# Memory attention: the key norm's squares summed by TensorE, and the query norm's sums placed over five pieces of the lane

## The chip, the cores and the metric

The kernel runs on one core of a Trainium2 chip. The metric is the device time of one execution in microseconds, the median of several runs. The engines named here are TensorE (PE, matrix multiply), VectorE (DVE), ScalarE (ACT) and the queue that issues weight loads (SP).

## The reference, cut to what matters

The program is two stacks of transformer blocks on 512 tokens of width 1024. Each of the first stack's two layers has an attention from the 512 tokens to 256 memory tokens, with 4 heads of width 256:

```python
def _rms(x, g):
    xf = x.astype(jnp.float32)
    y = xf * lax.rsqrt(jnp.mean(xf * xf, axis=-1, keepdims=True) + EPS)
    return (y * g.astype(jnp.float32)).astype(x.dtype)

def _memory_cross_attention(h, mem_h, w_q, w_kv, q_norm_g, k_norm_g, w_o):
    q = _rms(_split_heads(h @ w_q, XA_HEADS), q_norm_g)
    mk, mv = _split_cols(mem_h @ w_kv, (XA_HEADS * XA_HD, XA_HEADS * XA_HD))
    mk = _rms(_split_heads(mk, XA_HEADS), k_norm_g)
    mv = _split_heads(mv, XA_HEADS)
    logits = jnp.einsum('bhqd,bhkd->bhqk', q, mk).astype(jnp.float32) * (XA_HD ** -0.5)
    ...
```

What matters is the norm of queries and of keys: for each token and head the squares of 256 features are summed.

## The kernel before, in words

Features lie on the partitions, so a head of 256 features is two tiles of 128 partitions, 512 columns wide for queries and 256 for keys. `head_norm` (line 1960) norms four heads. ACT squares both tiles of a head (line 2015) into a buffer that holds two heads, so that the third head's squares wait for the first head's sum. DVE adds the two tiles of squares (line 2055, the pair). TensorE multiplies the result with a matrix of ones (line 1995), which sums over the partitions and gives the sum on all of them. When all four sums stand in banks 0 to 3, ACT takes Ln and Exp of all four (lines 2024 and 2027 or 2029) to get the factor, and DVE multiplies the eight tiles by factor and gain (line 2060).

Every projection is done in three multiplies per weight tile (lines 355 to 357): weights are loaded raw, ACT casts them to a high part (`hi_until`, line 302), DVE subtracts to get the low part (`lo_until`, line 314), each chunk in two halves. TensorE waits for the low part of a chunk. There are two buffers for split chunks, so the cast of a chunk waits until TensorE has used the chunk two before it; a raw buffer is loaded again when the low part is done.

`memory_attention` (line 3041) projects the queries, and then runs two more projections as a lane (`Lane`, line 422): work whose instructions are dealt out in steps between the instructions of the norms, on each of the three engines. The lane's position is a mark. The key projection is marks 0 to 8 (four chunks, two groups of 24 multiplies each), the value projection marks 8 to 12 (four chunks, one mark each). On TensorE the lane moves in quarters of a mark. On ACT and DVE it moves by whole chunks: for the keys to marks 2, 4, 6 and 8, for the values to 8, 9, 10 and 11. A step to a target runs until the mark isn't below the target (`Lane.to`). Each engine's queue holds these instructions in exactly that written order.

`lane.all_to(2)` runs the lane to mark 2. Then `lane.span` gives the marks over which the next norm deals out the lane (`Kernel.share`): in the query norm a quarter of the span passes before each sum on TensorE, behind each head's squares on ACT, and before each pair on DVE. On ACT and DVE the step to mark 4 contains the split of the third key chunk, the step to 6 that of the fourth, the step to 8 that of the first value chunk, the step to 9 that of the second. DVE's steps also take finished key groups out of their banks (line 858). `lane.all_to(9)` runs all engines to mark 9. The key norm then has a span of 9 to 12 with a `pace`: TensorE goes to mark 10 and does its four sums in a row, ACT goes on to 10.5 behind its squares, DVE to 10.5 behind its pairs. Behind the key norm the lane ends, and the scores follow (line 3080).

Of the kernel before, what the change touches and what calls it, by code (L numbers as in the profile page):

```python
# [381 lines left out]
def stage_sems(k, stage, *names, counts=None):  # L382

    lane = "main" if counts is None else "lane"
    lanes = ["main"] if k.lane else ["main", "lane"]
    k.entry = {}
    for x in lanes:
        for e, mark in k.latest[x].items():
            k.entry.setdefault(e, []).append(mark)
    k.loads, k.begun = [x for x in k.loads if len(x[1]) < 4] + k.begun, []  # L390
    out = []
    for name in names:
        engine, what = name.split(":")
        key = f"{stage}_{what}" if engine == "dma" else f"{engine}_{what}"
        if lane == "lane":
            key += "_2"
        if key not in k.signals:
            k.signals[key] = Signal(k, engine, key, lane)
        x = k.signals[key]
        x.base = x.held if counts else x.total  # L400
        if counts:
            assert what in counts, what
            x.held += counts[what]
            x = Window(x)
        out.append(x)
    return out
# [991 lines left out]
class Turn:  # L1398
# [56 lines left out]
    def ready(self):  # L1455
        return {(g, self.part): self.s_lo(g + 1) for g in range(KD)}
# [501 lines left out]


def head_norm(k, name, heads, w, dim, gain, scale_log=None, center=False, gate=None, sq=None, rr=None, ready=None,  # L1960
              gate_ready=None, pace=None, base=0, gated=False):

    nh = len(heads)
    s_mean, s_centered, s_sq, s_pair, s_sums, s_rr, s_dve_chain, s_gated, s_done = stage_sems(
        k, name, "pe:mean", "dve:centered", "act:sq", "dve:pair", "pe:sums", "act:rr", "dve:dve_chain", "act:gated", "dve:done")
    block = k.block
    per = len(heads[0])  # L1970
    bank = lambda h: k.ps[:, base + h % 4, 0:w]
    mbank = bank
    sqt = lambda h, i: sq[:, (h % 2) * per + i, 0:w]

    @block.tensor
    def _(pe):
        if not ready:
            k.share("pe", 0.25)
            k.join(pe, "pe", "dve", "act", "pool")
        if center:  # L1980
            for h in range(nh):
                for i, x in enumerate(heads[h]):
                    ins = pe.matmul(mbank(h), k.ones[:], x, start=i == 0, stop=i == per - 1)
                ins.then_inc(*s_mean.up(1))
        for h in range(nh):
            if not pace:
                k.share("pe", (h + 1) / nh)
            elif h % 4 == 0:
                k.share("pe", pace["pe"][h // 4])
            if ready and h < 4:  # L1990
                k.wait_bank(pe, base + h)
            elif h >= 4 and h % 4 == 0:
                pe.wait_ge(*s_rr(2 * (h // 4) - 1))
            pe.wait_ge(*(s_pair(h + 1) if per == 2 else s_sq(h + 1)))
            pe.matmul(bank(h), k.ones[:], sqt(h, 0), start=True, stop=True).then_inc(*s_sums.up(1))
        k.share("pe", 1)

    @block.scalar
    def _(act):
        if ready:  # L2000
            k.join(act, "pe")
        else:
            k.join(act, "pe", "dve", "act", "pool")
        if center:
            k.share("act", 0.3)
        for n4 in range(nh // 4):
            for h in range(4 * n4, 4 * n4 + 4):
                if center:
                    act.wait_ge(*s_centered(h + 1))
                for mark in ready(h) if ready else ():  # L2010
                    act.wait_ge(*mark)
                if h >= 2:
                    act.wait_ge(*s_sums(h - 1))
                for i in range(per):
                    act.activation(sqt(h, i), heads[h][i], ACT.Square).then_inc(*s_sq.up(1))
                if not pace:
                    k.share("act", (h + 1) / nh)
            if pace:
                k.share("act", pace["act"][n4])
            if ready and n4:  # L2020
                k.join(act, "dve")
            act.wait_ge(*s_sums(4 * n4 + 4))
            r = rr(n4)[:, :, 0:w]
            act.activation(r, k.ps[:, base:base + 4, 0:w], ACT.Ln, scale=1.0 / dim, bias=k.eps[:, 0:1]).then_inc(*s_rr.up(1))
            act.wait_ge(*s_rr(2 * n4 + 1))
            if scale_log is None:
                act.activation(r, r, ACT.Exp, scale=-0.5).then_inc(*s_rr.up(1))
            else:
                act.activation(r, r, ACT.Exp, scale=-0.5, bias=scale_log).then_inc(*s_rr.up(1))
        if gate and not gated:  # L2030
            k.share("act", 1)
            for mark in gate_ready or ():
                act.wait_ge(*mark)
            for h in range(nh):
                act.activation(gate(h), gate(h), ACT.Silu).then_inc(*s_gated.up(1))

    @block.vector
    def _(dve):
        k.join(dve, "pe", "dve", "act", "pool")
        link = Chain(dve, s_dve_chain)  # L2040
        if center:
            k.share("dve", 0.3)
            for h in range(nh):
                dve.wait_ge(*s_mean(h + 1))
                x = heads[h][0]
                dve.scalar_tensor_tensor(x, mbank(h), -1.0 / dim, x, ALU.mult, ALU.add).then_inc(*s_centered.up(1))
            dve.wait_ge(*s_centered(nh))
        for h in range(nh):
            if h % 4 == 0:
                if per == 2:  # L2050
                    for x in range(h, h + 4):
                        if not pace:
                            k.share("dve", (x + 1) / nh)
                        dve.wait_ge(*s_sq(2 * x + 2))
                        dve.tensor_tensor(sqt(x, 0), sqt(x, 0), sqt(x, 1), ALU.add).then_inc(*s_pair.up(1))
                k.share("dve", pace["dve"][h // 4] if pace else (h + 4) / nh)
                dve.wait_ge(*s_rr(2 * (h // 4) + 2))
            for i in range(per):
                x = heads[h][i]
                ins = dve.scalar_tensor_tensor(x, x, gain(h, i), rr(h // 4)[:, h % 4, 0:w], ALU.mult, ALU.mult)  # L2060
                if gate:
                    link(ins)
                else:
                    ins.then_inc(*s_done.up(1))
        k.share("dve", 1)
        if gate:
            for h in range(nh):
                for i in range(per):
                    x = heads[h][i]
                    if not gated:  # L2070
                        dve.wait_ge(*s_gated(h + 1))
                    dve.tensor_tensor(x, x, gate(h), ALU.mult).then_inc(*s_done.up(1))
    if ready:
        for b in range(4):
            k.bank_free[base + b] = s_rr(2 * (nh // 4) - 1)
    return [s_done(per * (h + 1)) for h in range(nh)]
# [964 lines left out]
def memory_attention(k, W, l):  # L3041
# [14 lines left out]
    if l == 0:  # L3056
        bias_rows(k, row[0:HEADS8, 0:640], row[0:N_BUCKETS, 640:], picked)
    lane = Lane(k)
    k_ready = project_feature(k, f"xak{l}", W[f"xa_k{l}"], D, lambda m, a, b: mk[:, m, a - SEQ:b - SEQ], (SEQ, ALL),
                              lane=lane, banks=(4, 5, 6, 7), rows=(lambda a, b: side_scale[:, a - SEQ:b - SEQ], memory))  # L3060
# [1 line left out]
                  list(range(TX, TALL)), lane=lane, banks=(4, 5, 6, 7), scaled=memory)  # L3062
    heads = [range(2 * h, 2 * h + 2) for h in range(4)]
    lane.all_to(2)
    lane.span = (2, 8.9)
    head_norm(k, f"xaqn{l}", [[q[:, m] for m in h] for h in heads], SEQ, SIDE,
              lambda h, i: k.col(f"xaq{l}", i), scale_log=k.eps[:, 1:2], sq=sq, rr=lambda n: rr,
              ready=lambda h: sum((q_ready(m) for m in heads[h]), []))
    lane.all_to(9)
    lane.span = (9, 12)  # L3070
    scaled = head_norm(k, f"xakn{l}", [[mk[:, m] for m in h] for h in heads], SIDE, SIDE,
              lambda h, i: k.col(f"xak{l}", i), sq=sq, rr=lambda n: rr2,
              ready=lambda h: sum((k_ready(m) for m in heads[h]), []),
              pace={"pe": [1 / 3], "act": [0.5], "dve": [0.5]})
    lane.end()
    units = [(h, it) for h in range(4) for it in range(TX)]

# [226 lines left out]
def odd_mixer(k, W):  # L3304
# [25 lines left out]
    lane.all_to(1)  # L3330
    lane.span = (1, 8.9)
    head_norm(k, "odqn", [[q[:, h]] for h in range(8)], SEQ, P, lambda h, i: k.col("odq"),
              scale_log=k.eps[:, 2:3], sq=L, rr=lambda n: rr[:, 4 * n:4 * n + 4],
              ready=lambda h: q_marks[h])
# [776 lines left out]
```

## Time and profile before

| | us |
|---|---|
| median of 3 runs | 3410.22 (3409.18 to 3412.68) |
| profiled execution | 3406.68 |
| its span, first to last instruction | 3404.6 |
| PE busy | 3228.1 |
| DVE busy | 1540.3 |
| ACT busy | 1140.1 |

Busy time is the time in which an engine had an instruction in work; matmuls overlap their neighbours, so a busy PE may still be at less than full rate. The mean granted clock of TensorE was 0.984 of full.

### The profile page before, as it was taken

What the parts mean: (1) busy time and instruction counts of PE and PEld (TensorE: products, weight loads), DVE (VectorE), ACT (ScalarE), POOL (GpSimd) and SP (SyncE); (2) the same over time, 40 slices, a digit from 0 to 9 for tenths busy, and PEclk for the clock granted to TensorE, in tenths of its full rate; (3) what the DMA queues carried; (4) which work ended last, traced back from release to release, by engine and by line L of the source; (5) the groups of instructions that cost most, each with busy time, mean ns of one, the idle gap of its engine ahead of it and who ended that gap; (6) DMA issues with size and microseconds to landing.
All of it is one profiled execution on the core that took longest, in us unless ns stands there. A gap on an engine that the chain in (4) does not pass through costs nothing. (4 is left out here: it accounts for less than half of the span.)

```text
span 3404.6 us, 40977 instructions
## 1 busy us (share of the span) xinstructions
PE 3228.1 (95%) x17376; PEld 2638.2 (77%) x17376; DVE 1540.3 (45%) x2145; ACT 1140.1 (33%) x1706; POOL 1.2 (0%) x6
## 2 busy tenths in 40 slices
PE   8889999999998898999998987999999999989998
PEld 6767788888776787888887865788888777578886
DVE  5746546554434564555423355622223454442333
ACT  4315443222325444322234235431112443342222
POOL 0000000000000000000000000000000000000000
PEclk9999999999999999999999999999999999999999
DMA  4212326772331131677322400322222342033332
GB/s 144 65 57 88 112 70 179 186 194 91 95 106 50 38 112 63 173 185 186 112 87 68 93 13 5 122 64 70 65 62 99 100 139 88 1 112 99 98 106 75
DMA packets 418149, 329.53 MB, mean 97 GB/s; under 512 B 23464, under 2 KB 358888, under 8 KB 417712
## 3 DMA queue, kind: packets, MB, share of 16 engines
q1 hardware_dynamic: 401872, 317.66, 31.4%
q10 hardware_dynamic: 16096, 9.26, 1.1%
q8 instruction: 138, 2.26, 0.3%
q14 instruction: 43, 0.35, 0.0%
HBM read 324.74 MB, written 2.15 MB: 96 GB/s over the span
## 5 line engine op out<-in xcount | busy, mean ns | idle before, releaser
L314 DVE TENSOR_TENSOR w_lo<-raw,w_hi 128x1024 fp32r<-128x1024 f32 (+1 forms) x494 | 570.0, 1196 | 771.8 <-ACT w_hi L302 766.3
L302 ACT CAST w_hi<-raw 128x1024 fp32r<-128x1024 f32 (+1 forms) x494 | 483.1, 1028 | 997.6 <-PE ps L357 737.1
L355 PE MATMUL ps<-slots,w_hi 128*128 128x512 f32 (+1 forms) x1680 | 660.9, 393 | 28.5 <-DVE w_lo L314 15.9
L357 PE MATMUL ps<-slots,w_lo 128*128 128x512 f32 (+1 forms) x1680 | 643.2, 383 | 0.0
L356 PE MATMUL ps<-slots,w_hi 128*128 128x512 f32 (+1 forms) x1680 | 642.5, 382 | 0.0
L355 PEld LDWEIGHTS ps<-slots,w_hi 128*128 128x128 f32 x1680 | 317.3, 189 | 102.1 <-issue 23.8
L356 PEld LDWEIGHTS ps<-slots,w_hi 128*128 128x128 f32 x1680 | 317.5, 189 | 64.4 <-issue 6.1
L357 PEld LDWEIGHTS ps<-slots,w_lo 128*128 128x128 f32 x1680 | 317.0, 189 | 62.3
L355 PE MATMUL ps<-hT_hi,w_hi 128*128 128x512 f32 (+2 forms) x992 | 341.7, 344 | 4.0 <-ACT arena L1053 1.8
L356 PE MATMUL ps<-hT_lo,w_hi 128*128 128x512 f32 (+2 forms) x992 | 336.8, 339 | 0.0
L357 PE MATMUL ps<-hT_hi,w_lo 128*128 128x512 f32 (+2 forms) x992 | 336.5, 339 | 0.0
L3972 DVE TENSOR_TENSOR arena<-arena,ps 128x512 f32<-128x512 f32 (+1 forms) x66 | 39.5, 599 | 433.6 <-ACT arena L3952 433.6
L355 PE MATMUL ps<-w_hi,hT_hi 128*128 128x512 f32 x536 | 214.3, 400 | 12.6 <-DVE w_lo L314 5.7
L355 PEld LDWEIGHTS ps<-hT_hi,w_hi 128*128 128x128 f32 (+1 forms) x992 | 187.3, 189 | 31.2 <-issue 8.3
L356 PE MATMUL ps<-w_lo,hT_hi 128*128 128x512 f32 x536 | 209.6, 391 | 0.0
L357 PE MATMUL ps<-w_hi,hT_lo 128*128 128x512 f32 x536 | 209.4, 391 | 0.0
L356 PEld LDWEIGHTS ps<-hT_lo,w_hi 128*128 128x128 f32 (+1 forms) x992 | 187.4, 189 | 22.0 <-issue 1.5
L357 PEld LDWEIGHTS ps<-hT_hi,w_lo 128*128 128x128 f32 (+1 forms) x992 | 187.1, 189 | 21.5
L3952 ACT ACTIVATE arena<-ps 128x512 f32<-128x512 f32 (+1 forms) x66 | 34.7, 526 | 471.0 <-PE ps L357 470.9
L355 PE MATMUL ps<-xT_hi,w_hi 128*128 128x512 f32 x352 | 138.6, 394 | 7.9 <-DVE w_lo L314 4.0
L356 PE MATMUL ps<-xT_lo,w_hi 128*128 128x512 f32 x352 | 138.0, 392 | 0.0
L357 PE MATMUL ps<-xT_hi,w_lo 128*128 128x512 f32 x352 | 137.9, 392 | 0.0
(404 smaller groups left out, 4295.8 us busy)
## 6 DMA issues: line engine op xcount, KB each, us to landing
scratch_sb<-in_ada_w SPq DMA_DIRECT2D x96, 512.0 KB, 6.5
raw<-in_ffn_w_in SPq DMA_DIRECT2D x88, 512.0 KB, 7.2
raw<-in_ffn_w_down SPq DMA_DIRECT2D x30, 1024.0 KB, 5.1
raw<-in_ffn_w_gate SPq DMA_DIRECT2D x44, 512.0 KB, 4.0
raw<-in_ffn_w_up SPq DMA_DIRECT2D x44, 512.0 KB, 5.3
raw<-in_ffn_w_out SPq DMA_DIRECT2D x20, 1024.0 KB, 5.1
raw<-in_ev_w_in SPq DMA_DIRECT2D x16, 1024.0 KB, 5.4
raw<-in_xa_w_kv SPq DMA_DIRECT2D x16, 1024.0 KB, 5.3
```

The lines of the kernel that those rows point to most:

```text
L302: act.copy(self.split_chunk(c)[0][:, half], self.raw_chunk(c)[:, half]).then_inc(self.split_hi, 1)
L314: ins = dve.tensor_tensor(lo[:, half], self.raw_chunk(c)[:, half], hi[:, half].bitcast(F32), ALU.subtract)
L355: pe.matmul(out, w[0], x[0], start=first, stop=False)
L356: pe.matmul(out, w[0], x[1], start=False, stop=False)
L357: return pe.matmul(out, w[1], x[0], start=False, stop=last)
L3952: act.activation(sil[:, m % 2, span(part)], gate_of(m, part), ACT.Silu).then_inc(*s_silu.up(1))
L3972: dve.tensor_tensor(act_t[:, m, span(part)], sil[:, m % 2, span(part)], up_of(m, part), ALU.mult).then_inc(*s_product.up(1))
```

## The change

`head_norm` gets an argument `paired`, true by default. Where a head has two tiles and `paired` is false, DVE adds nothing: TensorE multiplies both tiles of squares with the ones and accumulates them in one bank, and waits for both squares. The key norm of the memory attention is called so. The query norm keeps its pairs, and its span of lane marks becomes 2 to 6.9 where it was 2 to 8.9. The step to mark 9 behind it stays. Both layers' memory attentions are changed, and no other norm.

```diff
@@ head_norm
-              gate_ready=None, pace=None, base=0, gated=False):
+              gate_ready=None, pace=None, base=0, gated=False, paired=True):
...
     per = len(heads[0])
+    paired = paired and per == 2
...
-            pe.wait_ge(*(s_pair(h + 1) if per == 2 else s_sq(h + 1)))
-            pe.matmul(bank(h), k.ones[:], sqt(h, 0), start=True, stop=True).then_inc(*s_sums.up(1))
+            pe.wait_ge(*(s_pair(h + 1) if paired else s_sq(per * (h + 1))))
+            parts = 1 if paired else per
+            for i in range(parts):
+                ins = pe.matmul(bank(h), k.ones[:], sqt(h, i), start=i == 0, stop=i == parts - 1)
+            ins.then_inc(*s_sums.up(1))
...
-                if per == 2:
+                if paired:
@@ memory_attention
     lane.all_to(2)
-    lane.span = (2, 8.9)
+    lane.span = (2, 6.9)
...
-              pace={"pe": [1 / 3], "act": [0.5], "dve": [0.5]})
+              pace={"pe": [1 / 3], "act": [0.5], "dve": [0.5]}, paired=False)
```

## Rows read from the trace of the kernel before

**Rows 1.** The page, share of the span by engine.

```profile
PE 3228.1 (95%) x17376; PEld 2638.2 (77%) x17376; DVE 1540.3 (45%) x2145; ACT 1140.1 (33%) x1706; POOL 1.2 (0%) x6
```

**Rows 2.** Waits of PE, first and second memory attention: us in total, times, longest.

```profile
PE ps L1995 <- DVE arena L2055: 7.8, 4, 6.0
...
PE ps L1995 <- DVE arena L2055: 7.2, 3, 6.0
```

**Rows 3.** PE in order of time, first attention: start, duration, line, operation, [idle before].

```profile
391.61 1.10 PE L1995 MATMUL ps<-arena,ones_sb 128*128 128x512 f32 x2 [0.55 <-DVE arena L2055]
...
392.66 0.28 PE L356 MATMUL ps<-slots,w_hi 128*128 128x256 f32 x1
392.78 0.28 PE L357 MATMUL ps<-slots,w_lo 128*128 128x256 f32 x1
...
397.70 1.10 PE L1995 MATMUL ps<-arena,ones_sb 128*128 128x512 f32 x2
...
404.51 1.10 PE L1995 MATMUL ps<-arena,ones_sb 128*128 128x512 f32 x2 [0.69 <-DVE arena L2055]
...
407.59 0.40 PE L355 MATMUL ps<-w_hi,slots 128*128 128x512 f32 x1
...
413.06 1.02 PE L1995 MATMUL ps<-arena,ones_sb 128*128 128x512 f32 x2
...
425.50 2.04 PE L1995 MATMUL ps<-arena,ones_sb 128*128 128x256 f32 x4 [5.96 <-DVE arena L2055]
...
431.77 0.80 PE L355 MATMUL ps<-w_hi,slots 128*128 128x512 f32 x1 [1.59 <-DVE w_lo L314]
...
444.32 1.89 PE L3080 MATMUL ps<-arena 128*128 128x256 f32 x8
```

**Rows 4.** DVE in order of time, first attention.

```profile
394.59 2.36 DVE L314 TENSOR_TENSOR w_lo<-raw,w_hi 128x1024 fp32r<-128x1024 f32 x2 [0.71 <-ACT w_hi L302]
396.87 0.68 DVE L2055 TENSOR_TENSOR arena<-arena 128x512 f32<-128x512 f32 x1
...
419.45 5.39 DVE L2060 SCALAR_TENSOR_TENSOR arena<-arena,cols 128x512 f32<-128x512 f32 x8 [7.55 <-ACT arena L2029]
424.93 0.76 DVE L2055 TENSOR_TENSOR arena<-arena 128x256 f32<-128x256 f32 x2
```

**Rows 5.** ACT in order of time, first attention.

```profile
387.42 2.00 ACT L302 CAST w_hi<-raw 128x1024 fp32r<-128x1024 f32 x2 [3.24 <-DMA raw<-in_xa_w_kv]
...
393.51 2.00 ACT L302 CAST w_hi<-raw 128x1024 fp32r<-128x1024 f32 x2 [3.04 <-PE ps L357]
...
414.12 1.97 ACT L2024 ACTIVATE arena<-ps,eps_sb 128x2048 f32<-128x2048 f32 x1 [2.98 <-PE ps L1995]
...
426.81 1.58 ACT L2015 ACTIVATE arena<-arena 128x256 f32<-128x256 f32 x4 [6.17 <-PE ps L1995]
```

**Rows 6.** Stretches: busy of PE, PEld, DVE, ACT, POOL; clock; DMA share; GB/s.

```profile
419.50:425.50 6.00, 0.04 (x1) 0.03 (x1) 5.91 (x10) 1.14 (x4) 0.00 (x0) 0.95 0.00 0
425.50:427.50 2.00, 2.00 (x4) 1.14 (x4) 0.19 (x1) 0.69 (x2) 0.00 (x0) 0.50 0.00 0
...
1877.50:1881.00 3.50, 3.50 (x17) 2.90 (x16) 0.62 (x1) 3.31 (x6) 0.00 (x0) 1.00 0.00 0
...
2083.81:2087.22 3.41, 3.11 (x28) 2.88 (x28) 1.25 (x4) 0.07 (x1) 0.00 (x0) 0.51 0.00 0
```

**Rows 7.** PE in order of time, two waits in later stages.

```profile
1876.96 0.47 PE L355 MATMUL ps<-hT_hi,w_hi 128*128 128x512 f32 x1 [1.76 <-ACT arena L1053]
...
2084.11 2.83 PE L2411 MATMUL ps<-scratch_sb,arena 128*64 128x128 f32 x24 [1.77 <-DVE arena L2459]
```

**Rows 8.** ACT and PE in order of time, second attention.

```profile
1252.60 2.00 ACT L302 CAST w_hi<-raw 128x1024 fp32r<-128x1024 f32 x2 [2.70 <-PE ps L357]
...
1297.47 0.80 PE L355 MATMUL ps<-w_hi,slots 128*128 128x512 f32 x1 [1.59 <-DVE w_lo L314]
...
1310.63 1.67 PE L3080 MATMUL ps<-arena 128*128 128x256 f32 x7
```

## The prediction, made before the changed kernel ran

> **What bounds the kernel now.** I read the waits of TensorE (PE) first, then its instructions in order of time around the changed lines, then VectorE (DVE) and ScalarE (ACT) over the same stretch, and last the granted clock. TensorE is the engine that bounds the whole kernel [rows 1], so the change is worth what it does to TensorE's idle time in the two memory attentions. There the only long wait is the sums' wait for DVE's pair additions: 7.8 us in the first attention and 7.2 us in the second, 6.0 us of each in one piece [rows 2]. That piece is the first key sum.
>
> The reader is to see this order in the first attention [rows 3]: query sums at 391.61, 397.70, 404.51 and 413.06, with lane work between them; key sums at 425.50 after 5.96 us idle; the third value piece at 431.77; scores at 444.32. I call a unit of the lane a piece. Pieces 1 to 8 are key projections, 24 multiplies of 256 columns at 0.12 us each (392.66 to 392.78), 2.88 us; pieces 9 to 12 are values, 24 multiplies of 512, 5.47 us (407.59 to 413.06). A query sum costs 0.93 us (391.61 to 392.66 is 1.05, less one multiply).
>
> **Where the steps land after the change.** The lane stands at mark 2 when the query norm begins. With the span ending at 6.9 the four sums come at marks 3.225, 4.45, 5.675 and 6.9, on TensorE rounded up to the next quarter: 3.25, 4.5, 5.75 and 7 (before: 3.75, 5.5, 7.25, 9). DVE and ACT advance in whole chunks, marks 4, 6, 8. Before, their fourth step (8.9) ran to mark 9 and so contained the split of the second value chunk, which TensorE needs at piece 9. Now the fourth step (6.9) ends at mark 8. That split moves into the later step to mark 9: on ACT behind Ln and Exp, on DVE behind the eight multiplies of the query norm.
>
> **Early sums, part by part.** When TensorE finishes a key chunk, ACT may cast the next one, DVE subtracts, and only then adds the pair: piece 4 ended at 391.61 + 0.93 + 0.25 x 2.88 = 393.26, the cast began at 393.51, the subtraction 394.59, the pair 396.87, the sum at 397.70 [rows 3 to 5]. So a sum can run no earlier than 4.45 us after the boundary behind which its chunk stands. Before, sum 1 stood 1.5 pieces behind it (4.32 us, almost enough) and sum 2 1.25 pieces behind (3.60, a wait of 0.85). Now:
> - Sum 0: still 391.61, since its pair waits for a cast that a weight load released at 387.42 [rows 5]. TensorE had come to 3.75 at 390.90 (391.61, less 0.55 idle and the 0.16 by which one multiply overlaps the next) and comes to 3.25 at 389.46, so it waits 2.15.
> - Piece 4 ends at 391.61 + 0.93 + 0.75 x 2.88 = 394.70. Sum 1 at + 4.45 = 399.15; TensorE was there at 396.14, a wait of 3.0.
> - Sum 2 at 399.15 + 0.93 + 1.25 x 2.88 = 403.68, no wait (DVE adds this pair without a chunk in between).
> - Piece 6 ends at 403.68 + 0.93 + 0.72 = 405.33; sum 3 at + 4.45 = 409.78; TensorE was there at 408.21, a wait of 1.6.
>
> The last query sum is thus 3.28 us earlier than before, not two pieces earlier: the new waits eat the rest.
>
> **The moved split.** From sum 3 to the first query multiply took 419.45 - 413.06 = 6.39 us (Ln at 414.12, table loads, Exp), and the eight took 5.39 [rows 4, 5]. Now 409.78 + 6.39 = 416.17, and they end at 421.56. Behind them stand two take-outs (0.76 for two operations of that size [rows 4]) and the subtraction, 2.36 with 0.08 overlapped: done about 424.55, TensorE starts piece 10 (the second value chunk) at 424.6. It has come to mark 9 at 409.78 + 0.93 + 2.88 + 5.47 = 419.06. Wait: 5.5 us, where before the 5.96 us stood one piece later. ACT's cast of that chunk (416.1 to 418.1) is hidden behind DVE. Then 5.47 us of work: 430.1.
>
> **The clock.** In the old wait the granted clock fell from full (2.4 GHz) to half (1.2 GHz): 0.95 over the wait, 0.50 right after it [rows 6]. The price after the restart at 431.77 is (444.32 - 431.77) - 2 x 5.47 = 1.6 us, in the second attention (1310.63 - 1297.47) - 10.94 = 2.2 us [rows 3, 8]. The new 5.5 us wait is as long, so I charge it again: mark 10 at 431.7.
>
> **Key sums by the array.** Removed from DVE: 4 additions of 128x256, 0.4 us each, none of them next to TensorE's work any more. Added on TensorE: 4 matmuls. At half clock the old first key sum cost 1.31 us until ACT could square the third head (425.50 to 426.81); two matmuls at full clock take what one took at half, so again 1.31. The second head's two sums end 0.12 us after ACT would have wanted them. Then, as before, ACT squares two heads, casts the next value chunk and DVE subtracts: 426.81 to 431.77, 4.96 us. Together 6.4 us against 6.27 before: nothing is won, because the chain sum, square, cast, subtraction is not the pair additions' chain. What the unpaired sums do win is that they need not wait for the query multiplies; but these are already over, since the moved split waited for them. Restart at 431.7 + 6.4 = 438.1, plus 10.94: scores at 449.0, against 444.32. That is +4.7.
>
> In the restart's last 2.5 us TensorE is idle again. Two waits of the same length elsewhere, 1.76 and 1.77 us [rows 7], went both ways: behind one the clock stayed at 1.00, behind the other it was 0.51 [rows 6]. Price 0 or 1.6 us, per attention; I take it once of two, since I can't place it better.
>
> The Trainium skill (TensorE: Matmul & The Clock Gate, "HAM oscillation — how this bites in real kernels") says that an idle gap which lasts long enough puts the clock back to half and that the work after it pays. By that rule alone a short second wait would be free, and the total would lie 1.6 us lower than what I forecast; the trace agrees for the long waits and is silent for a wait of this length after the sums.
>
> **Second attention.** Same instructions. Its third key chunk was released by TensorE and not by a load (1252.60 against 387.42 + 865.7 = 1253.1, 865.7 being the distance of the two attentions by their restarts, 1297.47 - 431.77 [rows 3, 5, 8]: 0.5 us less to wait at sum 0), while its scores before stood 0.6 later from the dearer clock (1310.63 - 865.7 = 444.9). With the same clock price after: 449.0 + 0.6 - 0.5 = 449.1, so +4.2.
>
> **Sum.** 4.7 + 4.2 + 1.6 = +10.5 us on the profiled execution's 3406.68, that is 3417.2. Nothing downstream gives it back: attention starts with the scores, the key multiplies end before them (the key Ln and Exp run beside two value pieces), and what follows is a TensorE-bound chain. The median of the runs shown is 3410.22, 3.5 above the profiled one, so the predicted median is 3420.7.
>
> **Rivals.**
> - A, the forecast: 3420.7. Chance 0.70.
> - B, faster. One mechanism: if DVE's split of the second value chunk still stood ahead of the eight multiplies, TensorE would reach mark 10 without the long wait, at the old 419.5; key squares are ready at 420.0, the third and fourth head's at 422.9, the next cast at 424.9, the subtraction 427.2: restart 427.3 instead of 431.77, 4.5 us less, and up to 1.6 more if the clock stays. Twice that is -9 to -12, so 3399 to 3401. For it: [rows 2] show exactly this wait and the new sums do remove it. It decides on whether DVE's fourth step ends at mark 8 or 9. Against it: 6.9 is below 8, and DVE stops at the first mark not below its target. Chance 0.13.
> - C, the two halves cancel. The early waits (6.75 against 1.7 us before) are shorter than worked out, or the new long wait doesn't cost the clock (-1.6 and -2.2) and the second wait is free: 10.5 - 3.8 - 1.6 = +5, 3415. Chance 0.15, with small shifts both ways around it.
> - D, the change doesn't do what it says: the key sums stay hidden and the spread moves nothing, since the lane's total work is the same: 3410. Chance 0.02.
>
> **Range and chances.** Within 0.2% (6.8 us) is about what a measurement of this kernel can't tell from no change. The lower bound of the range is C without its luck, +4 (3414); the upper takes the second clock price in both attentions and one more of them, +14 (3424.5). A gives slower almost always, C mostly within: faster 0.13, same 0.14, slower 0.73.
>
> **What would show it.** In the profile after: query sums at about 391.6, 399.2, 403.7, 409.8; the first wait for the split of the value chunk (w_lo) of some 5.5 us near 419; no wait of the key sums for DVE; scores near 449 and 1315. Wrong if DVE's w_lo for that chunk ends before the eight multiplies begin, if the key sums start before 425, or if the waits at sums 0, 1 and 3 don't appear.

## The result: slower, by more than the range allowed

| | median, us | runs |
|---|---|---|
| before | 3411.48 (3409.18 to 3414.36) | 5 |
| after | 3425.27 (3424.04 to 3431.03) | 5 |

The ratio is 1.0045, with a 95% interval of 1.0032 to 1.0059: 13.8 us between the medians, where 10.5 had been worked out, and the time lies 0.8 us above the range's upper end of 3424.5. The profiled execution after has a span of 3423.5 us.

The waits of PE after, first and second attention (us in total, times, longest), answer to [rows 2]:

```profile
PE ps L355 <- DVE w_lo L314: 7.6, 2, 5.4
PE ps L1998 <- DVE arena L2059: 6.1, 3, 2.8
...
PE ps L1998 <- DVE arena L2059: 4.9, 3, 2.8
```

The first row came out word for word the same in the second attention. The wait of 6.0 us for a pair addition is gone. In its place TensorE waits 5.4 us for the low part of a weight chunk, and the query sums wait three times, up to 2.8 us, instead of once or twice for at most 0.7 us each.

PE in order of time, first attention, after, against [rows 3] (L1998 is the sum, L3084 the scores):

```profile
390.88 1.10 PE L1998 MATMUL ps<-arena,ones_sb 128*128 128x512 f32 x2 [1.81 <-DVE arena L2059]
398.40 1.10 PE L1998 MATMUL ps<-arena,ones_sb 128*128 128x512 f32 x2 [2.84 <-DVE arena L2059]
402.92 1.02 PE L1998 MATMUL ps<-arena,ones_sb 128*128 128x512 f32 x2
408.93 1.10 PE L1998 MATMUL ps<-arena,ones_sb 128*128 128x512 f32 x2 [1.41 <-DVE arena L2059]
423.77 0.80 PE L355 MATMUL ps<-w_hi,slots 128*128 128x512 f32 x1 [5.41 <-DVE w_lo L314]
431.27 3.97 PE L1998 MATMUL ps<-arena,ones_sb 128*128 128x256 f32 x16
437.48 0.50 PE L355 MATMUL ps<-w_hi,slots 128*128 128x512 f32 x1 [2.24 <-DVE w_lo L314]
450.09 1.89 PE L3084 MATMUL ps<-arena 128*128 128x256 f32 x8
```

The eight matmuls of the key sums run in one go (two records each), with no wait. DVE, after, against [rows 4] shows what stands where:

```profile
415.39 5.39 DVE L2064 SCALAR_TENSOR_TENSOR arena<-arena,cols 128x512 f32<-128x512 f32 x8 [6.61 <-ACT arena L2033]
420.70 0.75 DVE L858 TENSOR_TENSOR arena<-ps,arena 128x256 f32<-128x256 f32 x2
421.37 2.35 DVE L314 TENSOR_TENSOR w_lo<-raw,w_hi 128x1024 fp32r<-128x1024 f32 x2
435.06 2.36 DVE L314 TENSOR_TENSOR w_lo<-raw,w_hi 128x1024 fp32r<-128x1024 f32 x2 [11.34 <-ACT w_hi L302]
```

The subtraction for the second value chunk (421.37) stands behind the eight multiplies (415.39 to 420.78), DVE having been idle 6.61 us in front of them, and TensorE starts at 423.77, when it ends. ACT, after, against [rows 5]: the next squares wait for the first key sum, and the cast of the third value chunk stands behind them.

```profile
415.27 1.98 ACT L302 CAST w_hi<-raw 128x1024 fp32r<-128x1024 f32 x2
417.15 1.33 ACT L2019 ACTIVATE arena<-arena 128x256 f32<-128x256 f32 x4
432.41 1.58 ACT L2019 ACTIVATE arena<-arena 128x256 f32<-128x256 f32 x4 [13.93 <-PE ps L1998]
433.90 1.98 ACT L302 CAST w_hi<-raw 128x1024 fp32r<-128x1024 f32 x2
```

### The profile page after: what moved, and what is told of

Same layout as the page of the kernel before. It is cut to its first block and busy times, and to the rows that moved or that the text cites. A ratio compares the mean times of both kernels' runs of the same rounds, so it can differ in the third digit from the quotient of the medians.

```text
span 3423.5 us, 41001 instructions
## 1 busy us (share of the span) xinstructions
PE 3238.0 (95%) x17392; PEld 2646.0 (77%) x17392; DVE 1536.5 (45%) x2137; ACT 1140.3 (33%) x1706; POOL 1.2 (0%) x6
## 5 line engine op out<-in xcount | busy, mean ns | idle before, releaser
L356 PEld LDWEIGHTS ps<-slots,w_hi 128*128 128x128 f32 x1680 | 317.9, 189 | 65.2 <-issue 6.7
```

The lines of the kernel that those rows point to most:

```text
L356: pe.matmul(out, w[0], x[1], start=False, stop=False)
```

## Where the time went: by stretches

The two profiles can be laid side by side by an instruction that both have. I take DVE's last query take-out, 512 columns wide, as the start of an attention's stretch, and the first scores as its end. Its rows, before in both attentions and then after in both, there with three rows of PE in the second attention (the sum behind the longest early wait, the restart behind the key sums, the scores):

```profile
378.94 0.69 DVE L858 TENSOR_TENSOR arena<-ps,scale 128x512 f32<-128x512 f32 x1 [4.75 <-PE ps L357]
...
1246.79 0.69 DVE L858 TENSOR_TENSOR arena<-ps,scale 128x512 f32<-128x512 f32 x1 [4.75 <-PE ps L357]
```

```profile
378.38 0.69 DVE L858 TENSOR_TENSOR arena<-ps,scale 128x512 f32<-128x512 f32 x1 [4.75 <-PE ps L357]
...
1252.43 0.69 DVE L858 TENSOR_TENSOR arena<-ps,scale 128x512 f32<-128x512 f32 x1 [4.75 <-PE ps L357]
...
1269.95 1.10 PE L1998 MATMUL ps<-arena,ones_sb 128*128 128x512 f32 x2 [2.84 <-DVE arena L2059]
...
1310.92 0.50 PE L355 MATMUL ps<-w_hi,slots 128*128 128x512 f32 x1 [2.23 <-DVE w_lo L314]
...
1323.58 1.24 PE L3084 MATMUL ps<-arena 128*128 128x256 f32 x5
```

So the first stretch was 444.32 - 378.94 = 65.4 us before and 450.09 - 378.38 = 71.7 after; the second 63.8 before (to 1310.63, in [rows 8]) and 71.2 after. The stretch behind the second scores is 2094.0 us before and 2099.9 after. The table holds every run of this study, in us. "Behind" is the time from the second scores to the end of the span. "Half" is the part of it at the half clock, without the last 9 to 13 us, in which the clock is at half in every trace. The last column takes the median of before that was read together with each kernel (3410.85 to 3412.28).

| kernel | attention 1 | attention 2 | behind | half | median less before's |
|---|---|---|---|---|---|
| before | 65.4 | 63.8 | 2094.0 | 51 | |
| before_again_a | 65.6 | 64.1 | 2100.4 | 68 | |
| before_again_b | 65.2 | 63.9 | 2097.7 | 54 | |
| after | 71.7 | 71.2 | 2099.9 | 58 | +13.8 |
| e1_unpaired_only | 60.7 | 57.3 | 2099.1 | 61 | -8.0 |
| e2_span_only | 74.6 | 69.6 | 2098.1 | 61 | +15.0 |
| e3_span_7_9 | 73.0 | 70.7 | 2102.6 | 65 | +21.9 |
| e4_span_8_1 | 65.6 | 62.4 | 2101.1 | 65 | +2.0 |
| e5_splits_ahead | 56.7 | 54.9 | 2105.4 | 75 | -11.2 |
| e5_again | 56.6 | 54.8 | 2102.5 | 65 | |
| e6_filled_waits | 70.5 | 67.2 | 2098.4 | 54 | +12.2 |
| e7_split_before_ln | 64.9 | 61.5 | 2102.5 | 61 | -1.3 |
| e8_cast_between | 56.1 | 54.2 | 2106.2 | 78 | -10.2 |
| e9_filled_early_too | 67.7 | 65.6 | 2098.8 | 68 | +5.3 |

The two attentions together are 13.6 us longer after, close to the 13.8 between the medians. The two profiled executions themselves differ by 18.9 us of span: the stretch behind adds 5.9 us, and the part ahead of the first attention takes 0.6 off. The attentions repeat within 0.4 us in three profiles of the kernel before; the stretch behind them doesn't, and the profile on which the prediction rests was the shortest of the three there. Of the changed kernel there is one profile.

## The experiments

The first four undo parts, or move the span's end across one mark. A ratio is taken over all runs of both kernels and isn't the quotient of the two medians; the two differ by up to 0.0007.

**e1_unpaired_only** keeps the key norm's change and leaves the span:

```diff
-    lane.span = (2, 6.9)
+    lane.span = (2, 8.9)
```

> The key norm's sums by the array, and the query norm's span left at 2 to 8.9. Theory T (the place of the split of the second value chunk decides, the array is innocent): DVE's fourth step still ends at mark 9, so the split stays ahead of the eight query multiplies; TensorE reaches mark 10 at about 419.4, begins the key sums about 420.1, restarts at 427.3 instead of 431.77. 4.5 us less per attention, up to 1.6 more each if the clock stays: 9 to 12 us faster than the kernel before. Rival R1 (the array's doubled sums cost what the change lost): 8 more matmuls of 256 columns at 0.2 to 0.4 us on TensorE's path plus a longer chain to the third head's squares, 2 to 7 us slower than before.

Measured: 3402.89 us against 3410.85, ratio 0.9975 (0.9966 to 0.9984). PE in the first attention, the key sums and the restart behind them:

```profile
419.45 4.05 PE L1998 MATMUL ps<-arena,ones_sb 128*128 128x256 f32 x16 [0.64 <-ACT arena L2019]
426.63 0.50 PE L355 MATMUL ps<-w_hi,slots 128*128 128x512 f32 x1 [3.13 <-DVE w_lo L314]
```

The key sums start at 419.45, worked out 420.1, and the restart is at 426.63 where 427.3 less the 0.3 us by which this execution was earlier (its take-out at 378.61) had been worked out. The array's doubled sums are innocent; alone they gain. The attentions gain 4.7 and 6.5 us, together inside the 9 to 12 expected; the median gains 8.0, which is 1 us short of it. Behind the wait of 3.1 us the clock went to half for 3.4 us in the first attention and stayed at full in the second, which is most of the difference between the two gains. R1 falls.

**e2_span_only** is the other half:

```diff
-              pace={"pe": [1 / 3], "act": [0.5], "dve": [0.5]}, paired=False)
+              pace={"pe": [1 / 3], "act": [0.5], "dve": [0.5]})
```

> The span of 2 to 6.9, and the key norm's pairs still added by DVE. T: everything that lost time is in the span: some 13 us slower than before, as the changed kernel, at most 0.3 us per attention better because the first key sum is one matmul shorter. R1: no slower than before by more than 5 us, since the array does nothing new.

Measured: 3425.81 us, ratio 1.0043 (1.0031 to 1.0056). The whole loss is in the span. With the span at 6.9 the unpaired sums gain nothing that can be measured (3425.27 and 3425.81), where they gained 8 us with the span at 8.9: TensorE already waits for the moved split, until DVE is through with the query multiplies, so there is no wait left for them to take away.

**e3_span_7_9** and **e4_span_8_1** differ by 0.2 of a mark:

```diff
-    lane.span = (2, 6.9)
+    lane.span = (2, 7.9)
```

```diff
-    lane.span = (2, 6.9)
+    lane.span = (2, 8.1)
```

> As the changed kernel, with the span 2 to 7.9: DVE's fourth step ends at mark 8, the split of the second value chunk stays behind the multiplies, and the fourth query sum comes at mark 8 instead of 7, so the multiplies end about 2 us later. T: waits 1.6 at sum 1 and 3.0 at sum 2, then 8.4 us for the split; 16 to 19 us slower than the kernel before, 3 more than the changed kernel. Rival R2 (the early places of the sums cost, the split is hidden or cheap): between the kernel before and the changed one, 5 to 8 us slower than before.

> As the changed kernel, with the span 2 to 8.1: only 0.2 of a mark more than 7.9, but DVE's fourth step now ends at mark 9 and the split stands ahead of the multiplies. T: waits 0.85, 2.3 and 3.1 us at sums 1, 2 and 3, no wait at mark 9, restart behind the key sums at about 430.9; 0 to 5 us faster than the kernel before, and 15 to 20 us faster than the span of 7.9. R2: within 2 us of the span of 7.9.

Measured: 3432.74 us, ratio 1.0061 (1.0049 to 1.0074), and 3412.82, ratio 1.0003 (0.9995 to 1.0012). The 0.2 marks are worth 19.9 us, where 15 to 20 were expected. e4 itself is 2.0 us slower than before, with an interval that holds no change, where 0 to 5 us faster had been expected; its attentions are 1.2 us shorter together. First e3, then e4, DVE in order of time:

```profile
420.30 5.39 DVE L2064 SCALAR_TENSOR_TENSOR arena<-arena,cols 128x512 f32<-128x512 f32 x8 [11.17 <-ACT arena L2033]
...
426.27 2.35 DVE L314 TENSOR_TENSOR w_lo<-raw,w_hi 128x1024 fp32r<-128x1024 f32 x2
```

```profile
412.21 2.36 DVE L314 TENSOR_TENSOR w_lo<-raw,w_hi 128x1024 fp32r<-128x1024 f32 x2 [0.72 <-ACT w_hi L302]
...
422.73 5.39 DVE L2064 SCALAR_TENSOR_TENSOR arena<-arena,cols 128x512 f32<-128x512 f32 x8 [7.55 <-ACT arena L2033]
```

In e3 DVE was idle 11.17 us and then did the multiplies first; TensorE waited 8.3 us for the chunk. In e4 the split is in front. e3's median is 3 us above what was expected at most, and its profile doesn't show why: the attentions are only 14.5 us longer than before (16 worked out at the least; the clock stayed at full behind the early waits), and the rest lies in stretches that scatter.

**e7_split_before_ln** keeps all of the change and its early sums, and moves only the step to mark 9 in front of Ln on ACT and in front of the multiplies on DVE:

```diff
+            if ahead:
+                k.lane.to("act", ahead)
             act.wait_ge(*s_sums(4 * n4 + 4))
...
+                if ahead:
+                    k.lane.to("dve", ahead)
                 dve.wait_ge(*s_rr(2 * (h // 4) + 2))
...
-              ready=lambda h: sum((q_ready(m) for m in heads[h]), []))
+              ready=lambda h: sum((q_ready(m) for m in heads[h]), []), ahead=9)
```

> The changed kernel (span 2 to 6.9, sums at the same early marks) with one thing undone: ACT's and DVE's step to mark 9, which holds the split of the second value chunk, stands before Ln and before the eight multiplies. T: no wait at mark 9, key sums at about 424.5, restart at 430.7: 0 to 5 us faster than the kernel before and 13 to 18 faster than the changed one, though the early waits of 6.7 us per attention are still there. R2 (the early places of the sums cost): still 5 us or more slower than before.

Measured: 3410.26 us, ratio 0.9997 (0.9988 to 1.0005), some 15 us under the changed kernel. The last query sum and the key sums:

```profile
411.71 1.10 PE L1998 MATMUL ps<-arena,ones_sb 128*128 128x512 f32 x2 [1.41 <-DVE arena L2061]
...
426.43 3.98 PE L1998 MATMUL ps<-arena,ones_sb 128*128 128x256 f32 x16
```

The early waits are still there, and R2 in its form (5 us or more slower than before) falls. But they aren't free. From e1 to the changed kernel the median goes from -8.0 to +13.8, and of these 21.8 us the place of one split makes 15. The rest is between e7 and e1, which both have the split in front: 6.7 us of median, 8.4 us of attention time (126.4 and 118.0). The key sums of e7 start 2 us later than the 424.5 worked out, because the clock was at half behind the early wait for sum 1 (6.8 us of it in the first attention, 3.4 in the second). e7's Ln also stands behind a cast and a table load, so that not all of the 8.4 is the early waits'.

**e6_filled_waits** and **e9_filled_early_too** measure the clock, the term of my sum that was too small. TensorE multiplies a constant into columns that hold nothing at the time, while it waits:

```diff
+        def idle_work(n):
+            for x in range(n):
+                ins = pe.matmul(k.ps[:, base + 3, 256:512], k.ident, k.perms[:, 0:256], start=True, stop=True)
+            return ins
...
+                if early and h == 1:
+                    k.wait_bank(pe, base + 3)
+                    idle_work(early)
...
+                if fill:
+                    for b in range(4):
+                        k.wait_bank(pe, base + b)
+                    idle_work(fill[0])
                 k.share("pe", pace["pe"][h // 4])
...
+            if fill and h == nh - 1:
+                ins = idle_work(fill[1])
             ins.then_inc(*s_sums.up(1))
...
+              pace={"pe": [1 / 3], "act": [0.5], "dve": [0.5]}, paired=False, fill=(12, 5))
```

(`early` is 6 in e9 and absent in e6.)

> The changed kernel with idle work added on TensorE: 12 matmuls of a constant into unused columns of bank 3 while it waits at mark 9, and 5 behind the key sums before the restart. They compute nothing that is used. They should end before the waits end, so that only the granted clock changes. T: the waits' price is the clock, 2.0 and 1.7 us in the first attention and 2.4 and 1.7 in the second (time of the value pieces behind each wait against 5.47 per piece): 6 to 8 us faster than the changed kernel. Rival R3: the pieces behind a wait are slow for another reason (their chunks come late, the array is refilled), or the fillers come too late to help: within 2 us of the changed kernel.

> As e6_filled_waits, with 6 idle matmuls more in front of the second query sum, where TensorE waits 2.8 us. T (the clock is what my sum left out): no half clock in either attention; from the last query projection's take-out to the scores 68.0 us in the first and 65.3 in the second, where the changed kernel has 71.7 and 71.2, and e6 70.5 and 67.3 with a half clock behind that wait; the median 7 to 10 us under the changed kernel's. Rival R4: the clock behind the early wait falls by chance of phase and costs nothing on the path: the two stretches as in e6.

Measured: e6 3423.78 us (3415.84 to 3429.29), ratio 1.0029 (1.0018 to 1.0041); e9 3417.59, ratio 1.0012 (1.0003 to 1.0021). e9 in order of time, PE (L1980 is the idle work), and then its clock over both attentions:

```profile
419.23 5.34 PE L1980 MATMUL ps<-perms_sb 128*128 128x256 f32 x24
...
424.79 0.50 PE L355 MATMUL ps<-w_hi,slots 128*128 128x512 f32 x1 [0.22 <-DVE w_lo L314]
```

```profile
380.00:448.00 68.00, 64.74 (x364) 54.66 (x363) 35.05 (x49) 34.81 (x42) 0.00 (x0) 1.00 0.38 125
1245.00:1318.00 73.00, 70.44 (x392) 59.99 (x391) 35.27 (x48) 35.04 (x42) 0.00 (x0) 1.00 0.35 116
```

The clock never falls in these stretches, while DVE's multiplies and the split behind them stand nearly where they did (36.5 and 42.4 us behind the take-out, 37.0 and 43.0 in the changed kernel). The two attentions take 67.7 and 65.6 us (68.0 and 65.3 expected) instead of 71.7 and 71.2. The median is 7.7 us under the changed kernel's, or 8.5 by the distances from before, inside the 7 to 10 expected. R4 falls: the clock behind the early wait was on the path. e6 missed: its attentions were 5.2 us shorter than the changed kernel's, its median 1.5 us lower where 6 to 8 were expected. By the median alone R3 would stand; the shorter attentions, and e9, speak against it. Its profile has half clock behind the unfilled 2.8 us wait in both attentions, and 4.6 us more between the attentions. There 17 us ran at half clock, where the other profiles have 7 to 14 (10 in the changed kernel's); 6.8 us more at half can cost 3.4 us at most, and the rest has no known cause. Its runs scatter over 13 us.

**e5_splits_ahead** and **e8_cast_between** follow from this: if the order of DVE's queue decides, put the splits in front and the sums where they don't stand in the way. e5, against the changed kernel, beside e7's two insertions:

```diff
-    lane.span = (2, 6.9)
+    lane.span = (2, 8.9)
...
-              ready=lambda h: sum((q_ready(m) for m in heads[h]), []))
+              ready=lambda h: sum((q_ready(m) for m in heads[h]), []), ahead=10)
     lane.all_to(9)
+    @k.block.scalar
+    def _(act):
+        lane.to("act", 11)
+    @k.block.vector
+    def _(dve):
+        lane.to("dve", 11)
...
-              pace={"pe": [1 / 3], "act": [0.5], "dve": [0.5]}, paired=False)
+              pace={"pe": [2 / 3], "act": [0.5], "dve": [0.5]}, paired=False)
```

In e8 ACT's insertion stands between Ln and Exp.

> A version to beat both. Unpaired key sums and the span 2 to 8.9; ACT casts and DVE splits the third value chunk before the query norm's Ln and multiplies, the fourth before the key squares, and the key sums stand at mark 11 instead of 10. T: TensorE works through the eight multiplies (mark 9 at 413.1, mark 11 at about 424.9), the key sums run to 428.8, restart at 430.4 with only one value piece left, scores at 435.9 where the kernel before had 444.3: 8.4 us less per attention, some 17 us faster than before (14 to 20) and 8 or 9 faster than the unpaired sums alone. Rival: the cast in front of Ln (2.0 us and an unhidden table load of 1.28) and the later multiplies make the end of the key norm the new bound: scores no earlier than 439, 8 to 11 us faster than before, the same as the unpaired sums alone.

> As e5_splits_ahead, but ACT casts the third value chunk between Ln and Exp instead of in front of Ln. T: Exp ends 0.45 us earlier per attention; the restart of the last piece with it: 0 to 1 us faster than e5_splits_ahead. Rival: the split of the third value chunk is now done only at 419.6 and TensorE waits for it at mark 10: the same or up to 1 us slower.

Measured: e5 3400.38 us, ratio 0.9964 (0.9951 to 0.9978); e8 3401.33, ratio 0.9967 (0.9955 to 0.9980). Both beat both kernels; between e5, e8 and e1 (0.9975) the intervals overlap. e8's attentions are 0.6 us shorter each than e5's, as its expectation had it, and the median doesn't show it. Up to the scores e5 did what was worked out, 8.7 and 9.0 us less, with the scores at 435.39 and not behind 439, so that the rival falls. But the median's 11.2 misses the 14 to 20. Both profiles of e5 have, in both attentions, a new wait behind the first scores; first attention, e5_again:

```profile
PE ps L3097 <- ACT arena L2339: 2.3, 1, 2.3
```

The scores come so early that DVE is still at a split (435.54 to 437.89 in e5's first profile) and a take-out, and its first reduction of the scores comes at 438.47: the softmax is late. The stretch between the attentions is 804.5 us, 802.5 before. If those 2.0 us are this wait, it takes back some 4 us of the 17 in the two layers, and the other 2 lie within the scatter of the stretch behind. That it is this wait isn't shown: e1 has 804.2 there and e9 804.1 without it.

**before_again_a**, **before_again_b** and **e5_again** are the same kernels again.

> The kernel before once more, for its profile. The profiled execution of before is 4 to 5 us under the median of its runs and spent 51 us at half clock behind the second attention, where the other kernels spent 54 to 86. If that is the luck of the execution, this profile has the same 65.4 and 63.8 us in the two attentions within 2 us, and some 4 us more behind the second attention, with 60 us or more at half clock. If the later stages of the other kernels are slower for a reason of their own, this one shows 2094 us behind the second attention again.

> The same a second time, for the scatter of the stretch behind the second attention: 2094 to 2102 us if it is luck.

> e5_splits_ahead once more, for its profile: the first was 17.6 us shorter in the two attentions than before and 11.4 longer behind them, and its median gained only 11.2. If the stretch behind is luck: the same 56.7 and 54.9 us in the attentions and between 2098 and 2106 behind.

Measured: 3415.23, 3409.74 and 3400.35 us; the stretches are in the table above, and lie where they were expected, but that before_again_a's stretch behind is 6.4 us longer than before's and not some 4. The attentions repeat within 0.4 us. The stretch behind them lengthens with its time at half clock, 51, 54 and 68 us for 2094.0, 2097.7 and 2100.4, but not in proportion: the first step is 3.4 us more at half, which can cost 1.7 us, and 3.7 were measured. (By the trace's clock record the most that any profile here has is 78 us, and not the 86 of the expectation.) So a stretch behind of up to 2100.4, as after's and e1's, needs no cause in the change. Whether all of e5's (2105.4 and 2102.5) is luck stays open: both are above before's three, and so are e3's, e4's, e7's and e8's.

## Why the prediction was right in its steps and short in its sum

Worked out and measured, first attention, the measured times plus the 0.56 us by which that execution was earlier (378.94 - 378.38):

| step | worked out | measured |
|---|---|---|
| query sum 0 | 391.61 | 391.44 |
| query sum 1 (a wait of 3.0) | 399.15 | 398.96 |
| query sum 2, no wait | 403.68 | 403.48 |
| query sum 3 (a wait of 1.6) | 409.78 | 409.49 |
| multiplies begin | 416.17 | 415.95 |
| second value chunk begins | 424.6 | 424.33 |
| key sums begin | 431.7 | 431.83 |
| restart behind them | 438.1 | 438.04 |
| scores | 449.0 | 450.65 |

**Early sums, moved split, key sums:** right, in order and size, up to the restart (438.04 for 438.1). e3 against e4, and e7, show the moved split by themselves, e1 and e2 the key sums.

**Rival B** named the right point, whether DVE's step ends at mark 8 or 9: e3 and e4 stand on its two sides. Its size was wrong. It lets TensorE reach mark 10 at the old 419.5, but by the forecast's own steps mark 9 is reached only at 419.06 and mark 10 at 424.5, since the sums stand at earlier marks. e7 is B's case, the changed kernel with the split in front: the key sums began at 426.43 and the median is 1.3 us under before's, not 9 to 12. Near B's size came only e1, 8.0, which has no early sums.

**The clock:** this is the step that failed. The prediction charged the restart's idle 2.5 us "once of two", 1.6 us, and nothing for the early waits. It priced the restart by two waits of 1.76 and 1.77 us elsewhere [rows 7], which aren't as long, and gave no reason for leaving the clock behind the early waits of 1.6 to 3.0 us at nothing. The stretches of the changed kernel at half clock, first attention's restart, then second attention behind sum 1, at mark 9 and at the restart:

```profile
438.20:441.60 3.40, 3.40 (x10) 2.62 (x9) 2.15 (x2) 3.35 (x4) 0.00 (x0) 0.50 0.93 275
...
1271.10:1274.50 3.40, 3.40 (x18) 3.40 (x17) 0.42 (x1) 1.15 (x2) 0.00 (x0) 0.51 0.74 286
1295.00:1301.80 6.80, 5.00 (x12) 3.94 (x13) 1.75 (x2) 0.00 (x0) 0.00 (x0) 0.50 0.47 153
1312.00:1315.40 3.40, 3.40 (x10) 2.66 (x9) 1.79 (x2) 3.37 (x3) 0.00 (x0) 0.50 0.92 310
```

The restart paid in both attentions: (450.09 - 437.48) - 10.94 = 1.7 us in the first, and (1323.58 - 1310.92) - 10.94 = 1.7 in the second. So the reading by which that short wait is free fell too. The wait of 2.8 us at sum 1 paid in the second, 3.4 us at half clock or 1.7 us. That is 5.1 us for what I had put at 1.6, and the 3.5 between them account for the 3.1 by which the attentions' 13.6 exceeds 10.5. Behind the moved split the clock cost 2.0 and 2.4 us, where 1.6 and 2.2 had been charged. e9 bears this out: with the waits filled, the two attentions together take 133.3 us instead of 142.9, 9.6 us less, and the five prices add up to 9.5. The kernel before takes 129.2, and pays 1.6 and 2.2 for the clock itself. These prices are of one profiled execution; in e6 and e7, whose wait for sum 1 is the same, the clock fell behind it in both attentions.

**The range:** its upper end took "the second clock price in both attentions and one more", 10.5 + 3.2 or so. The measured 13.8 us uses that up whole, and would have been inside +14. What carried the time past the end is that before's median was 3410.22 from three runs and 3411.48 from five, 1.3 us, for which nothing was set aside. So the miss of 0.8 us is the clock term together with the luck of the median; the order of events was right.

## What to carry to other kernels

Where work is dealt out in steps, a number in the schedule acts only where it crosses a step's mark: ends of 7.9 and 8.1 differed by 20 us, ends of 7.9 and 6.9 by 8. Before moving such a number, write down for each engine what each step contains and what it then stands behind in that engine's queue; the instruction to look for is the one that another engine waits for. Removing a dependency (the unpaired sums) pays only while the thing it waited for isn't also waited for elsewhere. And a sum of waits on TensorE isn't complete without the clock behind each of them, the short ones too.

## What the runs showed of the hardware that I had not expected

- The granted clock fell to half behind waits of 2.24 and 2.84 us. Behind one and the same wait of 2.84 us it stayed at full in the changed kernel's first attention and fell in the second; in e6 and e7 it fell in both. Behind e1's wait of 3.13 us it fell in one attention of two. The price was 1.7 us where 3.4 us ran at half.
- Idle matmuls of 256 columns in the waits (24 records in 5.34 us) kept the clock at 1.00 over both attentions and took 7.7 us off the changed kernel's median, though they compute nothing.
- Three executions of one kernel differ by up to 6.4 us in the same 2100 us stretch, the longer ones with more time at half clock (51, 54, 68 us), which explains a part of it, while the attentions repeat within 0.4 us. One profile's own time can so lie 5 us from its kernel's median.
